# One load with a repeated source in place of four loads of a partition quarter each

**Profiler page.** One profiled execution on the slowest core, in us unless ns is written; L12 is line 12 of the kernel. 1 busy time (PEld: TensorE's weight loads), 2 busy tenths in 40 slices (PEclk: granted clock), 3 DMA queues, 4 the chain that ended last, 5 costly groups with the idle time before them and its releaser, 6 DMA issues.

```text
span 2369.3 us, 26473 instructions
## 1 busy us (share of the span) xinstructions
PE 1491.2 (63%) x8871; PEld 712.4 (30%) x8871; DVE 1361.2 (57%) x2909; ACT 851.5 (36%) x2312; POOL 607.7 (26%) x566
## 2 busy tenths in 40 slices
PE   6888866998477666656554655665565663444333
PEld 3343423543345533314321221432222340000000
DVE  2546465990130367655576856556686646666663
ACT  2333331100242174343553344264335423432332
POOL 1100000110000133333244333234424324343341
PEclk9999978999788878777876876877787795655555
DMA  4334227116732799999999999999999999999997
GB/s 133 100 99 117 77 76 194 72 71 165 287 102 86 281 362 395 403 402 417 400 397 415 388 418 393 418 397 377 419 385 403 418 401 420 404 398 419 400 394 291
DMA packets 196515, 722.27 MB, mean 305 GB/s; under 512 B 48310, under 2 KB 97832, under 8 KB 128680
## 3 DMA queue, kind: packets, MB, share of 16 engines
q0 software_dynamic: 77696, 550.01, 58.1%
q1 hardware_dynamic: 118552, 170.44, 20.6%
q10 hardware_dynamic: 144, 0.26, 0.0%
HBM read 685.00 MB, written 35.65 MB: 304 GB/s over the span
## 4 chain that ended last, share of the span: by engine, by line
DMA 33%; PE 19%; DVE 8%; ACT 6%; issue 5%; POOL 3%; another core or an unknown queue 0%; SPq 0%; ACTq 0%; POOLq 0%; DVEq 0%
DMA slots<-in_peer_uv,expert 26%; DMA wring<-in_w_tail 7%; PE bank L1437 5%; PE bank L1325 4%; POOL slots L1141 3%; DVE slots L1913 2%; PE bank L1449 2%; PE bank L1300 2%; ACT wdiag L1637 1%; ACT gg L1630 1%; PE bank L1365 1%; DMA sink<-in_attn_sinks 1%; ACT tail L1482 1%; PE bank L1242 1%; ACT L1625 1%
## 5 line engine op out<-in xcount | busy, mean ns | idle before, releaser
L1913 DVE CUSTOM_DVE_ANT_0 slots<-slots,xr 128x1024 f32<-128x1024 f32 x512 | 620.3, 1224 | 472.5 <-DMA slots<-in_peer_uv,expert 467.6
L1141 POOL DMA_INDIRECT slots<-in_peer_uv,expert x512 | 558.5, 1091 | 1264.0 <-PE bank L1437 845.6
L1437 PE MATMUL bank<-slots,wdiag 128*32 128x512 f32 x2048 | 400.4, 845 | 439.3 <-ACT wdiag L1637 439.2
L1625 ACT ACTIVATE gel<-dots 128x2 f32<-128x2 f32 x256 | 51.9, 203 | 637.7 <-DVE dots L1913 636.7
L1437 PEld LDWEIGHTS bank<-slots,wdiag 128*32 128x32 f32 x2048 | 50.4, 126 | 659.0 <-ACT wdiag L1637 608.9
L1325 PE MATMUL bank<-tail,wring 128*128 128x128 f32 x1280 | 180.1, 304 | 76.8 <-DMA wring<-in_w_tail 75.9
L1325 PEld LDWEIGHTS bank<-tail,wring 128*128 128x128 f32 x1280 | 169.2, 215 | 109.9 <-issue 76.1
L749 PE MATMUL bank<-xnT,wr 128*128 128x512 f32 x416 | 182.3, 597 | 17.5 <-DMA wr<-in_w_in 17.4
L340 PE MATMUL bank<-xnT,w 128*128 128x512 f32 x384 | 175.6, 616 | 0.0
L1637 ACT ACTIVATE wdiag<-cst,gg 128x32 f32<-128x32 f32 x512 | 136.6, 313 | 24.3 <-ACT gg L1630 1.1
L1630 ACT ACTIVATE gg<-gel,gate 128x1 f32<-128x1 f32 x512 | 122.8, 287 | 10.6 <-ACT gel L1625 0.4
(11 more groups left out here) (289 smaller groups left out, 2046.9 us busy)
## 6 DMA issues: line engine op xcount, KB each, us to landing
wring<-in_w_tail SPq DMA_DIRECT2D x128, 512.0 KB, 8.5
tail<-solve_dram SPq DMA_DIRECT2D x7, 2304.0 KB, 13.1
w<-in_w_in POOLq DMA_DIRECT2D x24, 512.0 KB, 4.9
wr<-in_w_in SPq DMA_DIRECT2D x5, 2048.0 KB, 8.1
solve_dram<-tok SPq DMA_DIRECT2D x32, 256.0 KB, 2.9
xr<-xf_dram SPq DMA_DIRECT2D x64, 128.0 KB, 8.2
slots<-in_peer_uv,expert POOLq DMA_INDIRECT x512, 13.8
solve_dram<-mats SPq DMA_DIRECT2D x16, 384.0 KB, 3.0
```

The source lines that it names most:

```text
L1141: pool.indirect_dma_start(slot(n), None, peer_uv, bass.IndirectOffsetOnAxis(ap=expert[:, at:at + 1], axis=0)).then_inc(row_in[n % NS], 16)
L1437: mm = nc.tensor.matmul(bank[f][32 * c:32 * c + 32, :], wdiag[:, at % 4, k, :], slot(2 * at + k)[:, D + f * 512:D + (f + 1) * 512], start= ...
L1625: nc.scalar.activation(gel[:, at % 4, :], dots[:, at % 4, :], ACT.Gelu).then_inc(gel_done, 1)
L1913: nc.vector.tensor_tensor_reduce(u_row, u_row, xr[:, g % 2, :], 1.0, 0.0, ALU.mult, ALU.add, dots[:, at % 4, k:k + 1]).then_inc(dot_done, 1)
```

**Old kernel.**

| what | before |
|---|---|
| time of the profiled execution | 2370.96 us |
| its span | 2369.3 us |
| PE busy | 1491.2 us, 63% of the span |
| DVE busy | 1361.2 us, 57% |
| ACT busy | 851.5 us, 36% |
| POOL busy | 607.7 us, 26% |
| software queue (the gathers and some weights) | 77696 packets, 550.01 MB |
| hardware queue (the sync queue's loads and stores) | 118552 packets, 170.44 MB |
| mean over the span | 305 GB/s |

**Reference program.**

```python
def peer_ffn(xn, w_q, sub_keys_1, sub_keys_2, u, v):
    ...
    def one_chunk(xt):
        ...
        gate = jax.nn.softmax(sc, axis=-1)
        act = jax.nn.gelu(jnp.einsum('cd,chkd->chk', xt, u[e]).astype(jnp.float32), approximate=False)
        return jnp.einsum('chk,chkd->cd', (gate * act).astype(xt.dtype), v[e])
```

**Modification.** The four loads of a group, each from the same 32 rows of `xf_dram` to one quarter of the partitions, become one. Its destination is all 128 partitions; its source is the 32 rows with a new outermost dimension of size 4 that does not move. The count that VectorE waits for is that of one load instead of four.

```diff
@@ -1067,8 +1067,8 @@
                 sp.wait_ge(xf_stored, 16 * (g // 4 + 1))
                 if g >= 2:
                     sp.wait_ge(dot_done, 32 * (g - 1))
-                for s in range(4):
-                    sp.dma_start(xr[32 * s:32 * s + 32, g % 2, :], xf_dram[32 * g:32 * g + 32, :]).then_inc(xr_in[g % 2], 16)
+                sp.dma_start(xr[:, g % 2, :], xf_dram[32 * g:32 * g + 32, :].rearrange("(a r) d -> a r d", a=1)
+                             .broadcast_to([4, 32, D])).then_inc(xr_in[g % 2], 16)
 
             def store(t):
 
@@ -1903,7 +1903,7 @@
 
                 g, at = u // 2, u * PAIRS + q
                 if u % 2 == 0 and q == 0:
-                    dve.wait_ge(xr_in[g % 2], 64 * (g // 2 + 1))
+                    dve.wait_ge(xr_in[g % 2], 16 * (g // 2 + 1))
                 if at >= 4:
                     dve.wait_ge(gel_done, at - 3)
                 for k in range(2):
```

**Forecast.** The prediction took the 16 DMA engines as the bound. Fourteen loads at 3.9 to 5.1 us more each gave 55 to 71 us, lowered to about 50, so 2427 us, with a range of 2388 to 2450 us.

**After the run.** Slower: a run takes 4.3% more time than it did.

The changed kernel took 2475.47 us (median; 2469.75 to 2479.5), the kernel before 2374.48 us (now 4 runs, 2367.55 to 2376.82). The ratio is 1.0434, with a 95% interval of 1.0406 to 1.0462. That is 101 us more, where about 50 us were forecast; the forecast range ended at 2450 us.

What follows compares the result with a forecast made beforehand.

Steps and rivals of the forecast that it cites:

- The DMA engines bound this part; PE, VectorE and the issues are off the chain: From 1000 to 2100 us: DMA share 1.00 to 1.01, PE and DVE little over half busy, sync queue off the chain.
- The cut follows the dimension of 4: In each group's joined load: source's outermost dimension 4 puts 32 rows on each of 4 engines, none on the other 12.
- The rival: Joined load still cut over all 16 engines, only ending packets and issues go: 2373 us; within 0.2% was given 0.10.
- A load costs 3.9 to 5.1 us more: Per joined load, 4 engines against 16: 5.2 against 1.3 us by bytes, 6.8 against 1.7 us by packet times.
- The discount for lagging engines: Over the stage's fourteen loads: 55 to 71 us lowered to about 50, as lagging engines may go faster.

**Why the direction was right and the size only half.**

The main cause: the new load, whose source has an outermost dimension of 4, runs on 4 DMA engines instead of 16, in a stage where all 16 are always busy, and its writes into the on-chip memory then slow the gathered rows of all engines for 20 us instead of 6. Of 124 us that the 14 loads cost, 38.6 are there also when they write to DRAM, and 76.0 come with the writes to the partitions. The count of packets shows the 4 engines: 132 for a load, 128 rows and 4 small ones, against 192 for the four loads before, 128 rows and 64; never more than 4 packets of the load are under way at once. A kernel with the same kind of load but all rows different, once with 4 and once with 128 as the source's outermost dimension, took 2466.1 and 2356.5 us. The order of dimensions was worth 109.6 us.

**"The DMA engines bound this part; PE, VectorE and the issues are off the chain": right.** VectorE's 512 products took 1225 ns each, before 1224. Its waits for gathered rows grew by 108 us, enough to cover the 101 us. What three issues fewer for each group are worth, no run tells apart; it is small beside this.

**"The cut follows the dimension of 4": right.** It had been taken from the Trainium skill ("DMA: Bandwidth & Descriptors", "Rules for kernel authors"), and the packets and the pair of kernels above bear it out. The rival, that the load is still cut over 16 engines, is ruled out by the same.

**"A load costs 3.9 to 5.1 us more": wrong; this is the step that failed.** The sum took the packets' duration as fixed and only moved them from 16 engines to 4. Measured against a kernel without the last 14 loads (2351.5 us), the 14 loads cost 124.0 us as changed and 23.0 us as before, so 8.9 and 1.6 us each: 7.2 us more, not 3.9 to 5.1. (That kernel keeps its first two loads in the changed form; this can shift the 23.0 us somewhat, not the 124.0.) The 124 us split in three:

| step between two kernels | us |
|---|---|
| no loads, to loads on 4 engines that write to DRAM (2351.5 to 2390.1) | 38.6 |
| the same, written to the partitions (to 2466.1) | 76.0 |
| the group's 32 rows four times instead of 128 different ones (to 2475.5) | 9.4 |

The first line is the work on 4 engines, whose excess over 16 was the prediction's only term. The second, twice as large, it did not have: while the 4 engines write their share of the partitions, by the cut 32 each, the gathers cost on average over all engines 56 us of engine time per MB instead of 38.8, for 20 us behind each load, at 291 GB/s in all. With the same load written to DRAM they cost 38.4, at 419 GB/s. The size fits: 14 loads x 20 us x (1 - 291 / 419) is 86 us by this estimate, and the second and third line together are 85.4.

**The stretch was already in the trace of the kernel before.** Its four loads of a quarter each had it for 6 to 7 us, when 16 engines write 32 partitions at a time: with 128 different rows but still by quarters the kernel took 2373.5 us and kept the stretch, while one load over all 128 partitions, of 128 different rows or of one row 128 times, took 2356.5 and 2357.3 us and had none. So it hangs on the destination and on how the load is cut, not on the repeat. That it is a matter of which engine writes which partitions is argued and not shown: the trace does not name the engine of a packet, and the kernels by quarters have four loads and 64 small packets where the others have one and 16. The small packets by themselves are not the reason, since the changed kernel has 4 and the longest stretch. The stretch stood in the window from which the prediction took its price, 2191 to 2199 us of the kernel before, at 326 GB/s in a stage of 400 and more:

```profile
DMA packets 474, 2.61 MB, mean 326 GB/s; under 512 B 95, under 2 KB 95, under 8 KB 217
```

It was read as the packet time of the load alone, and not as a slowing of everything beside it that lasts as long as the load.

**Why the cut stretches it.** Suppose that on an engine a load's packets and gather packets take turns, one for one. In the changed kernel that is 32 turns of about 0.46 us for a gather packet (8 KB at 56 us per MB) and 0.23 us for one of the load's (9.2% of 16 x 18 us over 115 packets, in an 18 us window inside the stretch), 22 us by this estimate and about 20 us in the trace. Before it is 8 turns, 5.5 us, and 6.1 us in the trace. Written to DRAM from 4 engines it is 32 turns of 0.31 and 0.16 us, 15 us, and 14 us in the trace. Fewer engines did not lessen the disturbance; they made it last longer.

The Trainium skill bears on this in two places. "DMA: Bandwidth & Descriptors", section "The descriptor swizzle", says that in a transfer to 128 partitions each engine writes one port of the on-chip memory; "SBUF — State Buffer", section "Door 1: The DMA port swizzle", says that partitions 0 to 31 reach only 8 of the 16 ports, and so do 0 to 63. By these rules a load by quarters, or one engine with 32 partitions, writes to ports that other engines' gathers are using. The runs agree in what they can show, that the destination and the cut decide; no run here shows a port.

**The discount for lagging engines: too small for the work on 4 engines.** The estimate for what 4 engines cost over 16 was 55 to 71 us, taken down to about 50. Written to DRAM the loads on 4 engines cost 38.6 us in all, and one load over 16 engines 5.1, so the excess is about 34. That the forecast came as near as half of the measured loss is in part luck: this term was too large where the other was missing. What hides the rest, the eight slots or another slack, was not tried.

Left open: the 9.4 us for the repeated rows. It is not clear of the noise, since the intervals of the two ratios overlap (1.0373 to 1.0411 and 1.0406 to 1.0462). The two kernels differ both in the repeat and in the spacing of an engine's rows (one row or four apart), so the repeat is not shown to be the reason.

**What to carry to other kernels.**

Where DMA is the bound, joining loads is not free: look at the outermost dimension of both sides of the new load, because a leading repeat of 4 put it on 4 engines here and cost 8.9 us where a load over 16 engines cost 0.4. That cheap load did not carry the rows that this kernel needs; no run here puts a group's 32 rows into all four quarters with one load over 16 engines. Count the packets of one load in a window: those beyond the data packets tell how many engines took part. And read GB/s microsecond by microsecond behind a small load, beside the DMA share: here a share that stayed nearly full with a rate that fell meant that the load slowed what ran beside it, and then its price is not its own bytes.

**What the runs showed of the hardware.**

- A load of 0.52 MB that goes by quarters of 32 partitions, or over 4 engines, raised the engine time of unrelated gathers from 38.8 us per MB to between 52 and 57 while it ran. Written over 128 partitions from 16 engines (38.6) or to DRAM from 4 (38.4) it did not.
- One row of 4 KB read for all 128 partitions was as fast as 128 different rows: 2357.3 and 2356.5 us.
- 14 loads of 0.52 MB over 16 engines cost 5.1 us together, though their packets alone take 0.218 x 6 = 1.3 us of all engines each, 18 us in all. So a stage with a DMA share of about 1.00 still hid most of them, also with the spread of the runs, some 7 us, allowed for.
